# Turning the normalised rows of a feed-forward stage with transposing DMAs instead of TensorE transposes

## The edit

The transposes on TensorE (`turn_h`) and their place between the `down` products go, with the wait that `down(g, 2)` had for the banks they used. SyncE's queue gets four transposing DMAs per group, behind the group's third load of gate and up weights; each reads one of the two row buffers and writes its quarter of `e_hTv` directly. `norm_x` waits for the DMA that read its buffer two tiles earlier. `put_h` waits for the tile's DMA and multiplies by the weights in place, where before it read the PSUM bank. The order of the work on VectorE is the same.

```diff
-            def turn_h(g, j):
-                tl = g * 4 + j
-                b = (4, 5, 0, 2)[j]
-                tp = bank[b].bitcast(BF16)
-                if j >= 2:
-                    w.wait_ge(s_rt1, l, "d", tl)
-                elif g > 0:
-                    w.wait_ge(s_rt1, l, "f", tl - 4 - j)
-                w.wait_ge(s_hb, l, "e", tl)
-                for c in range(8):
-                    i = e.transpose(out=tp[:, c * 128:(c + 1) * 128], in_=r_hb[j % 2][:, c * 128:(c + 1) * 128], identity=identb)
-                i.then_inc(*s_tr(l, "e", g, j))
...
             def down(g, j):
...
-                if j == 2 and g + 1 < 8:
-                    w.wait_ge(s_hTe, l, g + 1, 1)
...
             for j in range(4):
                 outproj(0, j)
-            for j in range(4):
-                turn_h(0, j)
...
                     outproj(g + 1, 3)
-                    turn_h(g + 1, 0)
-                    turn_h(g + 1, 1)
                 down(g, 1)
...
                 down(g, 2)
-                if nxt:
-                    turn_h(g + 1, 2)
-                    turn_h(g + 1, 3)
...
                 col = rinv(l, "e", tl)
                 if tl >= 2:
-                    w.wait_ge(s_tr, l, "e", (tl - 2) // 4, (tl - 2) % 4)
+                    w.wait_ge(s_ht[(tl - 2) % 4], l, (tl - 2) // 4)
                 e.tensor_scalar(out=r_hb[j % 2], in0=xs[tl % 7], scalar1=col, scalar2=None, op0=ALU.mult).then_inc(*s_hb(l, "e", tl))
 
             def put_h(g, j):
-                w.wait_ge(s_tr, l, "e", g, j)
-                if g > 0:
-                    w.wait_ge(s_up, l, (g - 1) * NF + NF - 1)
-                e.tensor_tensor(out=e_hTv[:, :, j * 128:(j + 1) * 128], in0=bank[(4, 5, 0, 2)[j]].bitcast(BF16).rearrange("p (c t) -> p c t", c=8),
-                                in1=nwv[:, l, 1, :].unsqueeze(2).to_broadcast([128, 8, 128]), op=ALU.mult).then_inc(*s_hTe(l, g, j))
+                w.wait_ge(s_ht[j], l, g)
+                e.tensor_tensor(out=e_hTv[:, :, tok(j)], in0=e_hTv[:, :, tok(j)], in1=nwv[:, l, 1, :].unsqueeze(2).to_broadcast([128, 8, 128]), op=ALU.mult).then_inc(*s_hTe(l, g, j))
...
                 e.dma_start(out=guv[pr % 3], in_=gu_d[pr % NP]).then_inc(*s_gu[pr % 3](l, pr))
+                if n == 2:
+
+                    for j in range(4):
+                        w.wait_ge(s_hb, l, "e", g * 4 + j)
+                        if g > 0:
+                            w.wait_ge(s_up, l, g * NF - 1)
+                        e.dma_start_transpose(out=e_hTv[:, :, tok(j)], in_=r_hb[j % 2]).then_inc(*s_ht[j](l, g))
```

More of the change, by code:

```diff
@@ L275, in emit @@
     s_yb0 = sig("pool_yb_zero")
-    s_tr = sig("pe_tr")
     s_hT = dma_sigs("x_turned", 4)
-    s_hTe = sig("dve_hT")
+    s_ht, s_hTe = dma_sigs("h_turned", 4), sig("dve_hT")
     s_psA = sig("pe_proj")
```

## What the kernel has to compute

```python
    for l in range(DEPTH):                       # DEPTH = 2
        h = rmsnorm(x, norm_mix_pre[l])
        p = h @ w_in[l]
        ...
        m = jnp.concatenate([y_f, y_g], axis=-1) @ w_out[l]
        x = x + rmsnorm(m, norm_mix_post[l])
        h2 = rmsnorm(x, norm_ffn_pre[l])
        f = (jax.nn.silu(h2 @ w_ffn_gate[l]) * (h2 @ w_ffn_up[l])) @ w_ffn_down[l]
        x = x + rmsnorm(f, norm_ffn_post[l])
```

## Where the time went without the edit

| | |
|---|---|
| time, median of 3 runs (lowest to highest) | 3229.11 us (3225.28 to 3229.97) |
| profiled execution: its own time, and its span on the slowest core | 3222.96 us, 3221.1 us |
| mean granted TensorE clock of that core, share of full speed | 0.958 |
| busy share of the span: TensorE (PE), VectorE (DVE), ScalarE (ACT), GpSimd (POOL) | 89%, 46%, 32%, 13% |
| share of the chain that ended last: PE; DVE; SyncE's queue (SPq); DMA; ACT | 81%; 4%; 4%; 3%; 3% |
| costliest PE lines: gate L666, down L648, up L673 | 657.3, 612.4, 659.9 us busy |

### One profiled run, no edit

How to read it: one execution, slowest core, us unless ns; L and a number is a source line. 1 busy time by engine, 2 the same in 40 slices (tenths; PEclk the granted TensorE clock), 3 DMA queues, 4 the chain that set the end, 5 groups by cost and what they waited for, 6 DMA issues and landing times.

```text
span 3221.1 us, 45342 instructions; the slowest of 8 cores (3204.4 to 3221.1 us)
## 1 busy us (share of the span) xinstructions
PE 2881.0 (89%) x15156; PEld 1372.1 (43%) x15452; DVE 1481.2 (46%) x2578; ACT 1037.5 (32%) x1960; POOL 431.4 (13%) x678
## 2 busy tenths in 40 slices
PE   2799766999999999999837997679999999999997
PEld 1344433444444444444313443334444444444443
DVE  2356754454444544443223566544444544444431
ACT  2455333223232232322124453332231322323221
POOL 1133112010100101000012331120100001000000
PEclk9899888999999999999969998889999999999999
DMA  7789367542534434333168882684425333253331
GB/s 163 202 176 182 83 185 188 185 143 100 177 121 142 141 109 171 111 138 106 58 174 200 182 184 72 191 197 170 151 92 182 127 134 141 100 183 114 129 110 48
DMA packets 247826, 463.92 MB, mean 144 GB/s; under 512 B 89840, under 2 KB 166192, under 8 KB 224048
## 3 DMA queue, kind: packets, MB, share of 16 engines
q1 hardware_dynamic: 162128, 311.52, 30.3%
q0 software_dynamic: 85472, 149.48, 18.7%
HBM read 406.97 MB, written 99.09 MB: 157 GB/s over the span
## 4 chain that ended last, share of the span: by engine, by line
PE 81%; DVE 4%; SPq 4%; issue 3%; DMA 3%; ACT 3%; POOL 1%; POOLq 1%; ACTq 0%; DVEq 0%
PE psum L666 19%; PE psum L648 19%; PE psum L673 19%; PE psum L409 8%; PE psum L623 7%; DMA arena<-w_in 1%; SPq L1413 1%; PE psum L406 1%; SPq L1458 1%; PE psum L506 1%; PE psum L636 1%; DMA arena<-c_dft 1%; PE psum L586 1%; PE psum L411 1%; PE psum L479 1%
## 5 line engine op out<-in xcount | busy, mean ns | idle before, releaser
L666 PE MATMUL psum<-arena 128*128 128x512 bf16 x2742 | 657.3, 380 | 8.2 <-DVE arena L1184 4.4
L673 PE MATMUL psum<-arena 128*128 128x512 bf16 x2750 | 659.9, 379 | 3.5
L648 PE MATMUL psum<-arena 128*128 128x512 bf16 x2766 | 612.4, 379 | 4.9 <-DVE arena L1209 2.2
L1209 DVE TENSOR_TENSOR arena<-psum,arena 128x512 bf16<-128x512 f32 x352 | 243.5, 692 | 739.7 <-PE psum L673 733.7
L881 ACT ACTIVATE arena<-psum 128x512 bf16<-128x512 f32 x352 | 210.2, 597 | 981.3 <-PE psum L666 981.1
L673 PEld LDWEIGHTS psum<-arena 128*128 128x128 bf16 x2816 | 275.9, 98 | 333.4 <-issue 2.0
L648 PEld LDWEIGHTS psum<-arena 128*128 128x128 bf16 x2816 | 273.2, 98 | 328.1 <-issue 5.7
L666 PEld LDWEIGHTS psum<-arena 128*128 128x128 bf16 x2816 | 269.6, 98 | 297.1 <-issue 7.5
L409 PE MATMUL psum<-arena 128*128 128x512 bf16 x1491 | 351.9, 382 | 35.0 <-DVE arena L1057 30.7
L922 DVE SCALAR_TENSOR_TENSOR arena<-psum,arena 128x1024 f32<-128x1024 f32 x128 | 164.2, 1283 | 320.5 <-ACT arena L720 289.4
L716 ACT ACTIVATE arena<-psum 128x1024 bf16<-128x1024 f32 x128 | 130.6, 1020 | 349.3 <-PE psum L648 240.0
(11 more groups left out here) (142 smaller groups left out, 2706.0 us busy)
## 6 DMA issues: line engine op xcount, KB each, us to landing
arena<-gu_d SPq DMA_DIRECT2D x176, 1024.0 KB, 5.3
arena<-x SPq DMA_DIRECT2D x32, 512.0 KB, 6.5
arena<-w_in SPq DMA_DIRECT2D x64, 256.0 KB, 4.7
arena<-x POOLq DMA_DIRECT2D x32, 512.0 KB, 12.8
xb_d<-arena POOLq DMA_DIRECT2D x32, 512.0 KB, 3.0
arena<-xb_d SPq DMA_DIRECT2D x32, 512.0 KB, 6.3
arena<-xb_d POOLq DMA_DIRECT2D x32, 512.0 KB, 11.5
y<-arena POOLq DMA_DIRECT2D x32, 512.0 KB, 3.0
```

The source lines that it names most:

```text
L648: i = e.matmul(bank[b0 + hf], lhsT=uTv[:, f, j * 128:(j + 1) * 128], rhs=wdv[:, f, hf * 512:(hf + 1) * 512], start=f == 0, stop=f == NF - 1)
L666: i = e.matmul(pg, lhsT=wv[:, 0, c, fs], rhs=e_hTv[:, c, :], start=c == 0, stop=c == 7)
L673: i = e.matmul(pu, lhsT=wv[:, 1, c, fs], rhs=e_hTv[:, c, :], start=c == 0, stop=c == 7)
L1209: e.tensor_tensor(out=uTv[:, f, :], in0=bank[1 + (f % 2) * 2], in1=r_sg[f % 2], op=ALU.mult).then_inc(*s_u(l, n))
```

## Measured

Slower: a run takes 1.6% more time than it did.

The changed kernel is slower: 1.0164 times the time before, with a 95% interval of 1.0140 to 1.0189. On 3228 us that is about 53 us; the profiled execution took 3280.57 us.

The account below looks back on a forecast made before the run. TensorE was taken to set the end in stage D. 26 us added at the two layers' stage starts less 25 us of transposes removed gave +1 us: 3230 us, within 3210 to 3250 us.

Parts of the forecast that it names:

- 25 us leave TensorE: Group ends in stage D: removing two 0.89 us transpose blocks at each of 14 ends saves 25 us on TensorE.
- The DMAs between groups are hidden: Between groups: last normalised tile is written some 18 us before the next gate product; median DMA landing is 9.0 us.
- A stage's start costs 13 us a layer: Start of stage D, where nothing hides the DMAs: about 13 us a layer, 26 us in two.
- The price of a DMA: Stage start: a landing of 9.0 us, plus most of a second issue at 2.8 us, less overlap.
- the second pair of tiles: Stage start: two row buffers make tiles 2 and 3 follow; about 2 us of TensorE become 8 to 11 us.
- The order of work: VectorE at stage start: weighting the first tile waits for a DMA, delaying the fourth tile's residual, 3 to 5 us.
- The strongest way to the other side: Stage start: down-weight loads slow first DMAs, or 14 us landings; start 20 us or more, 3244 us or over; slower 0.34.
- The case for faster: Stage start: DMAs land near the shortest 3.2 us, a start costs 7 us, time 3218 us; chance of faster 0.32.

## Afterwards

### Why the prediction was wrong

The prediction was no change that matters, 3230 us within 3210 to 3250 us. Measured were 1.0164 times the time before, about 3281 us.

The main cause: at the start of the feed-forward stage of each layer, where TensorE has nothing else to do, three of the four transposing DMAs run into the loads on GpSimd's queue, the 22 of the down weights (256 KB each) and four of 512 KB behind them, and take 17 to 24 us to land, where between the groups a transposing DMA takes 3.1 us. TensorE's gap before the first gate product is 48.4 us there; it was 11.1 us before the change. With those loads held back until the four transposes had landed, and nothing else changed, the same kernel took 3208.44 us, 0.9941 of the time before; the same delay in the kernel before gave 0.9998.

Point by point:

- *25 us leave TensorE: right.* The step was 14 group ends with two blocks of transposes of 0.89 us each. The groups got shorter by 1.78 us each, and with the first group of each layer put back on TensorE the kernel took 3202.5 us, 25 us less than before.
- *The DMAs between groups are hidden: right.* They land in 3.0 to 3.8 us there and no engine waits for them. The time to hide them, read as some 18 us, was 20 us in the trace of before (788.5 to 808.7 us).
- *A stage's start costs 13 us a layer: wrong, and this step turned the result.* It measured 48.4 - 11.1 = 37 us a layer on the profiled core. Two layers are 74 us, and 74 - 25 = 49 us of the 53 us. On the mean of the eight cores the two feed-forward stages, from the first product of the output projection to the last `down` product, grew by 51.5 us (2182.1 to 2233.6 us); what makes up the rest is open.
- *The price of a DMA was the failure inside that step.* The median landing of stage A, 9.0 us, was taken as the DMA's own price and put in for the second pair of tiles. There is no one price: a transposing DMA of 128 x 1024 bf16 lands in 3.1 us between the groups and with the loads held back, and in 17 to 24 us beside them. Stage A's 9.0 us lies between them, in a stretch (101 to 340 us) with the DMA engines 87% busy; that its load is what made them 9.0 was not tested.
- *The order of work was read as the cost: wrong.* The estimate of 13 us was made of the two row buffers, tiles 2 and 3 as a second pair, and VectorE held up ahead of the fourth tile's residual. (Its own terms, 3 to 5 us and 8 to 11 us less the 2 us they replace, add up to 9 to 14 us, so 13 us is already near their top.) The first tile's DMA held up nothing: VectorE weighted that tile at 531.1 us without a wait and went on with the fourth tile's residual at 532.3; its first wait was 14.0 us, for the second tile. With the collision taken away and this order kept, the start costs about 2 us a layer (13.2 against 11.1 us). With the order loosened by four row buffers and the collision kept, the kernel took 3270 us, 1.0134 of the time before: the transposes still landed 12 to 13 us after each other.
- *The strongest way to the other side was the right one, too cheap.* It named the down weights' loads and gave 20 us or more a start, 3244 us or over. The loads' issue stood in the trace just where the transposes would fall, 525 us, and the DMA engines' busy share of 0.99 from there to 560 us; what was missing was that in this stretch a transposing DMA is slowed from 3.1 us by a factor of five to eight, and not from 9 to 14 us.
- *The case for faster named its condition too:* landings near 3.2 us, 3218 us. With the collision removed all four landed in 3.1 to 3.2 us and the time was 3208 us, lower still because a start then costs 2 us and not 7.

Why the loads win so clearly is read from rows and not tested. In 16 us of the collision SyncE's queue moved 1053 packets with 0.26 MB, GpSimd's 1370 packets with 2.51 MB. By bytes the transposes had 9%, by packets 44%. This is what taking turns packet by packet would give, with packets of about 250 and 1830 bytes. With up to three transposes queued at once, in the run with four row buffers, the share by packets was hardly larger than with one (46% against 44%), so the turn seems to belong to the queue and not to the single DMA. The Trainium skill, page "DMA: Bandwidth & Descriptors", section "Queues, rings and completion order", states such turns between queues. The numbers here agree with it, if the profile counts the same packets.

TensorE's clock adds little. The granted clock was 0.50, the low level (1.2 GHz), from 551 to 577 us, while TensorE stood still. The first eight gate products take 3.57 us after a wait of 48.4 us, and the same 3.57 us after 13.2 us with the loads held back, and the eight up products behind them 2.55 and 2.86 us: the engine begins at its low level in either case.

### What to carry to other kernels

Before a transpose is moved from an idle TensorE to a DMA, ask what else the DMA engines carry in that very stretch: where TensorE is the limit the move gains what the transposes took (here 25 us); where TensorE waits anyway there was nothing to gain (here about 2 us a start were lost even with the loads held back). A landing time read in one stage may hold that stage's traffic as well as the transfer; take the price from a quiet stretch and then look for large loads at the new place. If such a load has time to spare, a wait that lets the small urgent transfers go first may turn the result round, as here from 1.0164 to 0.9941 of the time before. The mixed form, with the first group of each layer left on TensorE and the others turned by DMA, gave 0.9922, the lowest of all, though its interval (0.9904 to 0.9939) overlaps that of the held-back loads (0.9925 to 0.9956).

### What was not expected of the hardware

- A transposing DMA of 256 KB between two places of SBUF lands in 3.0 to 3.8 us between the groups, 28 of 28 in one layer, with the DMA engines 31% busy in the stretch measured (660 to 720 us), and in 17.2 to 23.8 us beside 22 loads of 256 KB (busy share 0.99 from 525 to 576 us).
- Transposing DMAs on one queue, issued while those loads run, came out 12 to 13 us apart even with all their inputs ready: they were slowed one after another, and their queue moved 68 packets in a us with two or three of them in it, 66 with one.
- Multiplying by the weights takes 1219 ns with source and target in SBUF, 1218 ns with the source in PSUM.
